# A seven-product block multiplication with its partial sums carried between PSUM banks, in the merge gates and the FFN input of a hybrid encoder block

**Profiler page.** One profiled execution on the slowest core, in us unless ns is written; L12 is line 12 of the kernel. 1 busy time (PEld: TensorE's weight loads), 2 busy tenths in 40 slices (PEclk: granted clock), 3 DMA queues, 4 the chain that ended last, 5 costly groups with the idle time before them and its releaser, 6 DMA issues.

```text
span 3540.0 us, 48448 instructions; the slowest of 8 cores (3519.8 to 3540.0 us)
## 1 busy us (share of the span) xinstructions
PE 3427.5 (97%) x17336; PEld 1590.7 (45%) x17336; DVE 2415.4 (68%) x4051; ACT 1024.9 (29%) x1560; POOL 319.4 (9%) x564
## 2 busy tenths in 40 slices
PE   5899999999999999999999999999999999999997
PEld 2444444444444444444444444444444444444445
DVE  2277776887578877877786564565547777777767
ACT  3256445111141111110266553411114101111015
POOL 1111010111000000000010000000100000000004
PEclk8899999999999999999999999999999999999998
DMA  9966554788946565654596433454573445454552
GB/s 194 157 108 106 85 93 87 132 144 140 195 80 123 105 111 98 117 97 91 95 200 133 72 66 62 73 96 81 90 166 60 83 85 96 78 96 84 96 95 96
DMA packets 108047, 377.42 MB, mean 107 GB/s; under 512 B 11297, under 2 KB 28705, under 8 KB 92449
## 3 DMA queue, kind: packets, MB, share of 16 engines
q0 software_dynamic: 75888, 314.97, 52.0%
q1 hardware_dynamic: 31922, 59.36, 5.8%
HBM read 672.44 MB, written 16.78 MB: 195 GB/s over the span
## 4 chain that ended last, share of the span: by engine, by line
PE 91%; DMA 6%; DVE 2%; issue 1%; ACT 1%; SPq 0%; DVEq 0%; POOL 0%; ACTq 0%; POOLq 0%
PE PS L488 49%; PE PS L478 28%; PE PS L803 6%; PE PS L533 4%; DMA SB<-xT 1%; DMA SB<-w_ada_c 1%; PE PS L686 1%; DMA SB<-w_in_l 1%; DVE SB L392 1%; DMA SB<-w_fi_l 1%; DMA SB<-w_fp_l 0%; DMA SB<-w_fo_l 0%; PE PS L925 0%; ACT SB L388 0%; PE PS L942 0%
## 5 line engine op out<-in xcount | busy, mean ns | idle before, releaser
L488 PE MATMUL PS<-SB 128*128 128x512 bf16 x8176 | 1776.8, 379 | 10.4 <-DMA SB<-w_fi_l 6.0
L488 PEld LDWEIGHTS PS<-SB 128*128 128x128 bf16 x8176 | 799.0, 98 | 983.8 <-issue 35.2
L478 PE MATMUL PS<-SB 128*128 128x512 bf16 (+2 forms) x5052 | 1074.4, 371 | 37.7 <-DVE SB L412 18.5
L478 PEld LDWEIGHTS PS<-SB 128*128 128x128 bf16 x5052 | 484.5, 99 | 584.3 <-issue 52.9
L388 ACT ACTIVATE SB<-PS 128x512 f32<-128x512 f32 (+2 forms) x546 | 328.5, 614 | 1437.9 <-DVE SB L392 744.9
L495 DVE TENSOR_TENSOR SB<-SB 128x1024 bf16<-128x1024 bf16 (+3 forms) x952 | 596.3, 654 | 176.6 <-PE PS L488 90.1
L388 ACT ACTIVATE SB<-SB 128x512 f32<-128x512 f32 (+5 forms) x790 | 462.9, 624 | 561.6 <-DVE SB L392 278.7
L392 DVE TENSOR_TENSOR SB<-PS,SB 128x512 f32<-128x512 f32 (+2 forms) x646 | 426.3, 673 | 266.2 <-PE PS L488 121.3
L412 DVE SCALAR_TENSOR_TENSOR SB<-PS,SB 128x512 f32<-128x512 f32 (+2 forms) x528 | 365.6, 712 | 238.2 <-PE PS L478 95.9
L392 DVE TENSOR_TENSOR SB<-SB 128x512 f32<-128x512 f32 (+6 forms) x639 | 377.0, 610 | 124.5 <-ACT SB L388 101.7
L412 DVE SCALAR_TENSOR_TENSOR SB<-SB,PS 128x128 f32<-128x128 f32 (+3 forms) x452 | 207.5, 462 | 99.6 <-PE PS L478 63.4
(11 more groups left out here) (56 smaller groups left out, 888.5 us busy)
## 6 DMA issues: line engine op xcount, KB each, us to landing
SB<-w_fi_l POOLq DMA_DIRECT2D x88, 1024.0 KB, 9.2
SB<-w_fp_l POOLq DMA_DIRECT2D x48, 768.0 KB, 7.4
SB<-w_in_l POOLq DMA_DIRECT2D x70, 512.0 KB, 7.0
SB<-xT SPq DMA_DIRECT2D x64, 512.0 KB, 23.6
SB<-w_ada_l POOLq DMA_DIRECT2D x64, 512.0 KB, 7.5
SB<-w_m_l POOLq DMA_DIRECT2D x32, 1024.0 KB, 8.5
SB<-w_ada_c POOLq DMA_DIRECT2D x32, 512.0 KB, 22.1
SB<-w_v_l POOLq DMA_DIRECT2D x32, 512.0 KB, 5.3
```

Of the source, the lines that this page charges most:

```text
L478: fns = [(lambda e, k=k: e.matmul(p.ap, w.ap[:, k * 128:(k + 1) * 128], H(acts[k], hf).ap, start=(k == 0), stop=(k == nk - 1))) for k in ks]
L488: fns = [(lambda e, k=k: e.matmul(p.ap, w.ap[:, k * 128:(k + 1) * 128], acts[k].ap, start=(first and k == 0), stop=(k == nk - 1), skip_gro ...
```

**Starting point.**

| | us |
|---|---|
| median of 3 runs | 3539.42 (3538.4 to 3540.81) |
| the profiled execution | 3541.15 |
| its span, slowest core (core 2) | 3540.0 |
| spans of the 8 cores | 3519.8 to 3540.0 |
| PE busy | 3427.5 (97%) |
| DVE busy | 2415.4 (68%) |
| ACT busy | 1024.9 (29%) |
| POOL busy | 319.4 (9%) |

**Reference program.**

```
mod = silu(c) @ w_ada + b_ada            # 6 x 2048: sh1, sc1, gt1, sh2, sc2, gt2
h   = rmsnorm(x) * (1 + sc1) + sh1
proj = h @ w_in                          # queries, keys, values, gates, ..., ma, mb
y_a, y_b = two chunked linear recurrences over proj
merged = sigmoid(ma) * (y_a @ w_up_a) + sigmoid(mb) * (y_b @ w_up_b)
x = x + gt1 * (merged @ w_o)
h = rmsnorm(x) * (1 + sc2) + sh2
gate, up = split(h @ w_ffn_in)           # 2048 -> 2 x 5632
x = x + gt2 * ((silu(gate) * up) @ w_ffn_out)
out = rmsnorm(x) * final_norm_w
```

**Patch.**

`strassen` becomes `winograd`, in both stages. It also has seven products of 8 matmuls in four banks. The weight sums are four operations of 1024 columns (one of them in place). The first product (bank a) is copied by ACT to bank b, the second (c) by ACT to SBUF (`t`). Three later products accumulate onto bank b, and DVE reads b in between, with three additions in all. One product (d) stands by itself, and one accumulates onto a.

The right sides are four new ones: t1 replaces the second frame half of the even tiles in place, and t2, t3 and t4 have tiles of their own. `make` is 32 operations of 512 columns, `again` is 16. Before they were 8 + 8 + 16 (512, 1024 and 512 columns) and 8 (1024 columns).

The evacuation of a call swaps which results sit in PSUM. In the merge the order of the eight banks becomes 4, 0, 5, 1, 6, 2, 7, 3.

In FFN quarter 0 the ten modulation chunks are loaded into one buffer of 4 KB at 192 KB with its own semaphore, two after each of j = 1 to 5, without a lag. They no longer take slots of the ring. That buffer is also the place of the activations j = 10 and 11, and of the norm's factors (`rsD`, 190 to 194 KB) just before the FFN.

```diff
-        def strassen(wp, hk, bs, ring_s, ring_t, evac, ring_t2=None):
+        def winograd(wp, hk, bs, ring_s, ring_t, evac, ring_t2=None):
             n = hk * 128
             a22, a12, a21, a11 = [wp.cols(i * n, i * n + n) for i in range(4)]
-            s5, s1, s2 = ring_s(), ring_s(), ring_s()
-            tt16(s5, a11, a12, ALU.add, n)
-            tt16(s1, a11, a22, ALU.add, n)
-            tt16(s2, a21, a22, ALU.add, n)
-            b4 = wp.ap.rearrange("p (b c) -> p b c", c=n)
-            vtt(b4[:, 1:3, :], b4[:, 1:3, :], b4[:, 0:4:3, :], ALU.subtract, [wp], [wp.cols(n, 3 * n)], 2 * n, key=-10.0)
-            c, d, a, b = [bank(dbank()) for _ in range(4)]
-            u, su = ring_t(), (ring_t2 or ring_t)()
-            product(d, s5, bs['22'], True)
-            act(u, d, AF.Copy, key=-6.0)
-            product(c, a22, bs['21-11'], True)
-            tt(u, c, u, ALU.subtract)
-            product(a, s1, bs['11+22'], True)
-            tt(su, a, u, ALU.add)
-            product(c, s2, bs['11'], False, True)
-            product(d, a11, bs['12-22'], False, True)
-            tt(su, su, c, ALU.subtract)
-            tt(su, su, d, ALU.add)
-            product(a, a12, bs['21+22'], False, True)
-            tt(u, a, u, ALU.add)
-            product(b, a21, bs['11+12'], True)
-            tt(su, b, su, ALU.add)
-            evac(u, d, c, su)
+            s1, s2, s4 = ring_s(), ring_s(), ring_s()
+            tt16(s1, a21, a22, ALU.add, n)
+            tt16(s2, s1, a11, ALU.subtract, n)
+            tt16(s4, a12, s2, ALU.subtract, n)
+            tt16(a21, a11, a21, ALU.subtract, n)
+            a, b, c, d = [bank(dbank()) for _ in range(4)]
+            u, t = ring_t(), (ring_t2 or ring_t)()
+            product(a, a11, bs['11'], True)
+            act(b, a, AF.Copy, key=-6.0)
+            product(c, s1, bs['t1'], True)
+            act(t, c, AF.Copy, key=-4.0)
+            product(b, s2, bs['t2'], False, True)
+            tt(u, b, t, ALU.add, key=-4.0)
+            product(d, s4, bs['22'], True)
+            product(b, a21, bs['t3'], False, True)
+            tt(t, b, t, ALU.add, key=-4.0)
+            tt(u, d, u, ALU.add)
+            product(a, a12, bs['21'], False, True)
+            product(b, a22, bs['t4'], False, True)
+            evac(a, u, b, t)
...
             def make():
                 for i in range(hk):
-                    e_, o_ = ev[i], od[i]
-                    vtt(sums[i].ap, H(e_, 0).ap, H(o_, 1).ap, ALU.add, [H(e_, 0), H(o_, 1)], [sums[i]], 512, key=-8.0)
-                    four = rr(e_.cols(0, 2048), 512)
-                    vtt(rr(both[i], 512), four[:, 0:4:2, :], four[:, 1:4:2, :], ALU.add, [e_, o_], [both[i]], 1024, key=-8.0)
+                    sub(t3[i], bs['22'][i], bs['t1'][i])
+                    sub(t2[i], t3[i], bs['11'][i], ALU.add)
+                    sub(t4[i], bs['21'][i], t2[i])
                 for i in range(hk):
-                    for x, y in ((H(od[i], 0), H(ev[i], 0)), (H(ev[i], 1), H(od[i], 1))):
-                        vtt(x.ap, x.ap, y.ap, ALU.subtract, [x, y], [x], 512, key=-8.0)
+                    sub(bs['t1'][i], bs['t1'][i], bs['11'][i])
             def again():
                 for i in range(hk):
-                    mid = ev[i].cols(512, 1536)
-                    s_ = sums[i].ap.rearrange("p (n c) -> p n c", n=1).broadcast_to([128, 2, 512])
-                    vtt(rr(both[i], 512), rr(mid, 512), s_, ALU.add, [mid, sums[i]], [both[i]], 1024, key=-8.0)
+                    sub(t3[i], t2[i], bs['11'][i])
+                for i in range(hk):
+                    sub(t4[i], bs['21'][i], t2[i])
...
-        def ada_some(n):
+        def ada_some(n, own=None):
...
-                    ada_chunk(m, wload(w_ada_d[m - 32], 2048, lag=5.0, slot=5 if nslot[0] == 5 else None), 0.0)
+                    if own:
+                        ada_chunk(m, wpair(own, w_ada_d[m - 32], psem[7]), 0.0)
+                    else:
+                        ada_chunk(m, wload(w_ada_d[m - 32], 2048, lag=5.0, slot=5 if nslot[0] == 5 else None), 0.0)
...
                         dring[:] = [4, 0, 5, 1, 6, 2, 7, 3]
...
-                    act(sg, c12, AF.Silu)
-                    act(c11, c11, AF.Silu)
-                    tt(H(actT[j], 0), c21, c11, ALU.mult)
-                    tt(H(actT[j], 1), c22, sg, ALU.mult)
+                    act(c12, c12, AF.Silu)
+                    act(sg, c11, AF.Silu)
+                    tt(H(actT[j], 1), c22, c12, ALU.mult)
+                    tt(H(actT[j], 0), c21, sg, ALU.mult)
...
-                        ada_some(2 if j in (3, 5, 7, 8, 9) else 0)
+                        ada_some(2 if 0 < j < 6 else 0, sb(192 * KB, 2048, BF16))
```

More of the change, by code:

```diff
@@ L539, in rr, with right_sides, sub @@
             return t.ap.rearrange("p (n t) -> p n t", t=c)
-        def right_sides(acts, sums, pairs):
+        def right_sides(acts, t2, t3, t4):
             ev, od = acts[0::2], acts[1::2]
             hk = len(ev)
-            both = [t[0].cols(0, 1024) for t in pairs]
-            bs = {'11': [H(t, 0) for t in ev], '22': [H(t, 1) for t in od], '12-22': [H(t, 1) for t in ev],
-                  '21-11': [H(t, 0) for t in od], '11+22': sums, '11+12': [t[0] for t in pairs], '21+22': [t[1] for t in pairs]}
+            bs = {'11': [H(t, 0) for t in ev], '21': [H(t, 0) for t in od], '22': [H(t, 1) for t in od],
+                  't1': [H(t, 1) for t in ev], 't2': t2, 't3': t3, 't4': t4}
+            def sub(out, x, y, op=ALU.subtract):
+                vtt(out.ap, x.ap, y.ap, op, [x, y], [out], 512, key=-8.0)
             def make():
                 for i in range(hk):
-                    e_, o_ = ev[i], od[i]
-                    vtt(sums[i].ap, H(e_, 0).ap, H(o_, 1).ap, ALU.add, [H(e_, 0), H(o_, 1)], [sums[i]], 512, key=-8.0)
-                    four = rr(e_.cols(0, 2048), 512)
-                    vtt(rr(both[i], 512), four[:, 0:4:2, :], four[:, 1:4:2, :], ALU.add, [e_, o_], [both[i]], 1024, key=-8.0)
+                    sub(t3[i], bs['22'][i], bs['t1'][i])
+                    sub(t2[i], t3[i], bs['11'][i], ALU.add)
+                    sub(t4[i], bs['21'][i], t2[i])
                 for i in range(hk):
-                    for x, y in ((H(od[i], 0), H(ev[i], 0)), (H(ev[i], 1), H(od[i], 1))):
-                        vtt(x.ap, x.ap, y.ap, ALU.subtract, [x, y], [x], 512, key=-8.0)
+                    sub(bs['t1'][i], bs['t1'][i], bs['11'][i])
             def again():
                 for i in range(hk):
-                    mid = ev[i].cols(512, 1536)
-                    s_ = sums[i].ap.rearrange("p (n c) -> p n c", n=1).broadcast_to([128, 2, 512])
-                    vtt(rr(both[i], 512), rr(mid, 512), s_, ALU.add, [mid, sums[i]], [both[i]], 1024, key=-8.0)
+                    sub(t3[i], t2[i], bs['11'][i])
+                for i in range(hk):
+                    sub(t4[i], bs['21'][i], t2[i])
             return bs, make, again
@@ L1031, in build_nc @@
             m_new = [sb(Z + KB * i, 512, BF16) for i in range(24)]
-            m_rights, m_sums, _ = right_sides(hT, m_new[:8], [m_new[8 + 2 * i:10 + 2 * i] for i in range(8)])
+            m_rights, m_sums, _ = right_sides(hT, m_new[:8], m_new[8:16], m_new[16:])
             def upload(i, fc, src):
@@ L1051, in ev_m @@
                 def ev_m(c11, c12, c21, c22):
-                    tha[0], tha[1], thb[0], thb[1] = c11, c_tha(), c_thb(), c22
-                    act(tha[1], c12, AF.Tanh, scale=0.5)
+                    tha[0], tha[1], thb[0], thb[1] = c_tha(), c12, c_thb(), c22
+                    act(c12, c12, AF.Tanh, scale=0.5)
+                    act(tha[0], c11, AF.Tanh, scale=0.5)
+                    act(c22, c22, AF.Tanh, scale=0.5)
                     act(thb[0], c21, AF.Tanh, scale=0.5)
-                    act(c11, c11, AF.Tanh, scale=0.5)
-                    act(c22, c22, AF.Tanh, scale=0.5)
                 if fc < MPLAIN:
@@ L1065, in merge_a @@
                     if fc == MPLAIN:
-                        dring[:] = list(range(8))
-                    strassen(wp, 8, m_rights, c_s, c_tha, ev_m, c_thb)
+                        dring[:] = [4, 0, 5, 1, 6, 2, 7, 3]
+                        dpos[0] = 0
+                    winograd(wp, 8, m_rights, c_s, c_tha, ev_m, c_thb)
                 dense(w_upa_d[fc], yT[0:8], ev_ua, w=upload(0, fc, w_upa_d))
@@ L1142, in build_nc @@
             t_new = [sb(HT + KB * i, 512, BF16) for i in range(24)]
-            rights, right_sums, right_again = right_sides(mg, t_new[:8], [t_new[8 + 2 * i:10 + 2 * i] for i in range(8)])
+            rights, right_sums, right_again = right_sides(mg, t_new[:8], t_new[8:16], t_new[16:])
             acc3 = sb(MG + 22 * KB, 1024, F32)
@@ L1157, in evac @@
                     sg = r_t()
-                    act(sg, c12, AF.Silu)
-                    act(c11, c11, AF.Silu)
-                    tt(H(actT[j], 0), c21, c11, ALU.mult)
-                    tt(H(actT[j], 1), c22, sg, ALU.mult)
```

(6 more changed lines are left out.)

**Effect.** New time over old: 0.9971, so close to no change.

The changed kernel takes 0.9971 of the time of the kernel before, with a 95% interval of 0.9958 to 0.9984 (7 runs of each). By the kernel before's 3540.8 us in that comparison this is 10.3 us less, 3530.5; the plain median is 3532.15. The forecast was 3532.6, which is 6.8 us less than the 3539.4 it started from.

What follows compares the result with a forecast made beforehand. PE, busy 97%, was taken to bound the kernel at its own matmul rate. The terms -6.0 - 2.8 - 1.0 + 2.0 + 1.0 = -6.8 us, from the 3539.4 median, gave 3532.6 us; range 3525 to 3546, the forecast's own 3528 to 3537.

Steps and rivals of the forecast that it cites:

- The modulation's own buffer, the gain: FFN quarter 0, first half: both PE waits on `w_fi_l` go, -6.0 us, and the clock drop behind, -2.8 us.
- The same buffer, the price: FFN quarter 0: ten chunks in series, some 10.3 us each, late landings holding DVE; +1.0 us, bounds 0 to 15.
- the 18 us of cover: FFN quarter 0: modulation chain done at 1122, activation 10 first written in the same place at 1140.
- The hand-overs in bank b: Block calls: PE waits for ACT's copy or DVE's reads between accumulations on b; +2.0 us, range 0 to 25.
- rival D: Block calls, bank b: a third of the modulation instructions wrongly placed, 18 us instead of 2, 3549 us; chance 0.15.
- The start of the merge: First half, 600 to 620 us: less DVE load shortens PE's wait and clock loss; -1.0 us, between 0 and -6.5.
- what is late next there is nothing that I can see: FFN quarter 0, after the `w_fi_l` waits go: no next late load seen; bounds of that gain -8.8 and 0.
- DVE and ACT: Whole kernel, busy times: DVE falls by 286 us to about 2130; ACT, 64 us more, is near 1090.
- Rival E: Merge matmuls: spacing follows DVE's load, changing 1766 us by less than 1/280, 6.3 us; at best 3526; chance 0.02.
- Rival B: Start of the merge gives back most of its 6.5 us; -12.3 us in all, 3527 us; chance 0.14.

Runs made afterwards that it cites:

- e2_wino_only: The changed kernel with the modulation chunks of FFN quarter 0 left in the ring of weight slots; ratio 0.9998 to the kernel before.
- e5_ffn_only: The changed kernel with the old block product, right sides, evacuation and bank order in the merge; ratio 0.9965 to the kernel before.
- e1b_ada_only: The kernel before with only the modulation chunks of FFN quarter 0 moved to their own buffer, timed again; ratio 0.9972 to the kernel before.
- e6_dve_load: The changed kernel with weight sum s1 computed three times and s2 and s4 twice in each call; ratio 1.0021 to the kernel before.
- e3_wo_slots: The changed kernel with ring slots 0 and 3 exchanged during the first half's output projection; ratio 0.9950 to the kernel before, 3523 us.

**Why the prediction was right, and where it wasn't.**

The time, 0.1% from the forecast, came out of a sum with one loss missing and gains too small, which nearly cancelled; that it was met so closely is luck. It flatters the forecast besides: the kernel before measured 1.4 us more than at first, so the time was missed by 2.1 us, and the change, -10.3 instead of -6.8, by 3.5.

*The modulation's own buffer, the gain (-8.8).* Right in kind and size. Alone it measured -9.0 us in FFN quarter 0, and the clock stays at 1.00. Two experiments close off the other reading: without the change of the block product it is there in full, and with the earlier place alone it is not.

*The same buffer, the price (+1.0).* Small as forecast, but the working was off. In the changed kernel the modulation instructions waited for their loads, in the DVE group of 2048 elements,

```profile
L412 DVE SCALAR_TENSOR_TENSOR SB<-SB 128x2048 bf16<-128x2048 bf16 x64 | 146.2, 2285 | 1.7 <-DMA SB<-w_ada_l 1.7
```

1.7 us in all, next to nothing on PE. But the chain doesn't turn in 10.3 us. POOL's timeline has a load once a block call, and the last at 1131.02, not 1122:

```profile
1107.20 0.53 POOL L429 DMA_DIRECT2D SB<-w_ada_l  x1 [2.92 <-DVE SB L412]
1115.85 0.53 POOL L429 DMA_DIRECT2D SB<-w_fi_l  x1 [8.11 <-PE PS L488]
1119.45 0.53 POOL L429 DMA_DIRECT2D SB<-w_ada_l  x1 [3.08 <-DVE SB L412]
1127.93 0.53 POOL L429 DMA_DIRECT2D SB<-w_fp_l  x1 [7.95 <-PE PS L488]
1131.02 0.53 POOL L429 DMA_DIRECT2D SB<-w_ada_l  x1 [2.56 <-DVE SB L412]
```

The chain goes at the pace of the call, 12.1 us. The last load is used 7.4 us after its issue, and DVE writes the activations right behind it:

```profile
1138.44 2.29 DVE L412 SCALAR_TENSOR_TENSOR SB<-SB 128x2048 bf16<-128x2048 bf16 x1 [0.65 <-DMA SB<-w_ada_l]
...
1140.91 0.76 DVE L392 TENSOR_TENSOR SB<-SB 128x512 bf16<-128x512 f32 x2 [0.17 <-DVE SB L412]
```

It ends at 1141, as the eighth call does: the 18 us of cover were none. With the lag this showed as 13.9 us.

*The hand-overs in bank b (+2.0).* Right in kind, and small as forecast. L488 waited 2.8 + 0.7 = 3.5 us on DVE and not for as much as 0.2 us on ACT, against 1.9 and 0.8 before, 0.8 us more in all. The plan fills such gaps: taking the cover away wholly costs 0.07 us a call in one run and at most 0.04 in the other. The rival D (0.15) priced them as if the order were that of the program text.

*The start of the merge (-1.0).* The term was mis-sized: 4.1 to 5.4 us in every kernel that has the new form in the merge. I had seen the place and its ceiling of 6.5 us, and argued that the chain at the end of the recurrences is not touched. The wait for it shrank all the same, from 4.69 to 1.59 us. That the planner filled the time beside it otherwise is the likely reading; no run takes it apart.

*The wait on `w_o_l` (+7.8).* This was missing altogether, and it is the largest error. The step that failed is "what is late next there is nothing that I can see", applied stage by stage to the functions in the diff only. The output projection isn't in the diff; but its first loads take the slots that the merge's last weights leave, in an order that follows from when DVE is done with them. In the kernel before the block's planned margin was 9.5 us and in the changed one 0.3. By itself it would have put the time at 3540.4, outside the forecast's own range of 3528 to 3537; the gains that were too small brought it back.

*The FFN after quarter 0 (no term).* The prediction has nothing for it, and the stage gained 2.2 us in the changed kernel, 4.5 in `e2_wino_only` and 2.5 in `e5_ffn_only`, against 1.2 in `e1b_ada_only`. In `e6_dve_load` it is 0.3, which would fit DVE's load, but single cores spread by more than that. Where it comes from stays open.

*DVE and ACT.* Predicted 2130 and 1090, measured 2155.5 and 1085.0. The durations of DVE's instructions add up to 281 us less, near the 286 predicted. Busy time falls by 260 only. Back-to-back instructions overlap in the records (two of 0.69 us show as 1.29), and that overlap adds up to 187 us before and 166 after: the missing 21 us.

*The spacing of matmuls.* Rival E is refuted within the bound given: 280 in 60 us again, with DVE busy for 40.8 and 26.3 us; 60 / 280 is 214 ns before and after. The Trainium skill, page "TensorE: Matmul & The Clock Gate", section "Back-to-back issue gap", gives a sustained 131 ns for 512 columns. The trace doesn't agree: no window shown here is below 214 ns.

Rival B (3527), given 0.14, had the start of the merge right: 5.3 of its 6.5 us came back. Without the new wait, which it lacks too, the change is at 3523 (`e3_wo_slots`).

**What to carry to other kernels.**

Where the bound engine has no gaps, work taken off another engine is worth only the few gaps it fills, and the loads that share a ring or queue with the changed stage are worth more than the stage: follow the slots past the end of the diff, and compare for each early load its planned landing with its first use. A margin of 0.3 us in the plan is none when the landing takes 28.1 us where the plan has 23.6. In a kernel ordered by a planner, a shorter distance between dependent instructions costs little as long as other ready work exists, while a small change of the order anywhere can put a needed load last. When the sum comes out right, compare the stages: here +7.8 and -4.3 stood behind a forecast that missed by 2 us.

**What the runs showed of the hardware.**

- After 4.6 us of idle TensorE the granted clock was 0.50 from 900 to 906 us, as it was 0.54 after the 4.38 us wait in the kernel before. In both cases the lower level cost about 3 us on top of the wait (14 and 15 matmuls in 6 us, where 27.8 fit).
- Removing 260 us of DVE work changed neither the matmul spacing (214 ns) nor the granted clock in the merge (1.00 in both).
